# Context pieces of the first expert layer in later rounds, and the shared expert's residual and down one round further back

## The chip, the cores and the metric

The kernel runs on one core of one Trainium2 chip. The metric is the device time of one execution in microseconds, as the median of several runs. A profile of one execution is taken beside them; its span is counted from the first to the last instruction that it records.

## What is computed

The reference is a pair of two-layer networks, one after the other, on 256 tokens of width 1024. The first has in each layer a token mixer (attention and spatial gating) and a mixture of 64 experts, 8 for each token, beside a shared expert that every token passes through. The second has an attention layer, which also reads 256 context tokens, and a recurrent layer. Cut to what the change touches:

```python
# first network, expert layer, l = 0 and 1
hb = jax.nn.silu(xb @ w_gate[e]) * (xb @ w_up[e])
yb = (hb @ w_down[e]) * ws[:, None]            # for each expert e and its tokens xb
shared = (jax.nn.silu(xt @ ws_gate) * (xt @ ws_up)) @ ws_down
y = routed + shared
x = layer_norm(ALPHA * x + gate2 * y, ln2_g[l], ln2_b[l])

# second network, first layer: the context's queries, keys and values depend on ctx alone
hc = rmsnorm(ctx, norm1_g[0]) * (1.0 + csc1) + csh1
qkv = hc @ w_qkv
qc = rmsnorm(queries of qkv, q_gain); kc = rmsnorm(keys of qkv, k_gain); vc = values of qkv
```

All data are 32-bit. The weights of an expert are 3 MB: gate, up and down, 1 MB each.

## The kernel before

**Rounds.** An expert layer takes its 64 experts in 26 rounds (PLAN, line 23: one, two or three experts in each). The loop of moe_pe (from `for p, new, Q, ks in rounds(l)`) goes over p from -1 to 25, and `new` is p + 1. In each pass TensorE turns the hidden values of round p (L1697) and the selection of round `new` (L1705), multiplies the gathered tokens by the gate weights of `new` (the gate group, L1713), the hidden values of p by its down weights (the down group, L1742), the tokens by the up weights of `new` (the up group, L1713 again), adds the weighted rows of p into four PSUM banks that hold the layer's sum (L1810), and gathers tokens for a later pair of rounds (L229 on `rounded`, into banks 2 and 3). A round's gate, down and up group take the same time on TensorE whether it has one expert or three, but three times the weights.

**Weight loads.** moe_sp issues every load on SP's queue, in program order: for each pass the gate weights of `new`, the down weights of p, the up weights of `new`. Each load goes into the next slot of a ring (Slots.take, load at L323) of 10 slots of 1 MB in layer 0 and 11 in layer 1 (EXTRA). Before it issues, SP waits for the matmuls that read the slot's last weights. SP takes one after the other, so all that stands behind a waiting load waits too.

**Shared expert.** Its gate runs ahead of the rounds. In the pass with `new == SHARE` (12) SP loads ws_up and ws_down behind the up weights, and TensorE runs the shared up (L229 on `arena`), four transposes of the product (L1789), the residual ALPHA * x as eight matmuls into the four sum banks (L1795) and the shared down (L1643, sixteen). VectorE multiplies gate and up, scales ws_down by the layer's gate, and copies the turned product out of PSUM bank 3 ("shared hw"). The key ("shared", l) is signalled by the last down matmul; it frees ws_down's slot.

**Context pieces.** The second network's context work rides along in layer 0: each piece has a seat (p, x), where x = 0 is behind the gate group, 1 behind the up group and 2 inside the gather. PIECE_ROUNDS lists them. "rows" turns and normalizes the context; ("qkv", n) is one of six projections, with a load of 1 MB on SP (early_sp) in the same ring, 32 matmuls (L229 on `arena`), and on ScalarE a Square, a root and a copy, on VectorE a sum and a scaling in the next seat (n = 5, the values, has the copy alone); "keys" and "queries" are four transposes each (L1383 for queries) and a copy. When the last of them are done, POOL saves the context's queries, keys and values in HBM (moe_pool, L1548); layer 1 loads them again.

Of the kernel before, what the change touches and what calls it, by code (L numbers as in the profile page):

```python
# [27 lines left out]
SHARE = 12  # L28
# [204 lines left out]
def program(nc, D, out):  # L233
    ctx = ExitStack()
    with ctx:
# [89 lines left out]
        def freed(pe, old):  # L325
            for key in old:
                reach(pe, *at[key])

        def reach(pe, sem, n):

            if reached.get(sem, 0) < n:
                pe.wait_ge(sem, n)
                reached[sem] = n
# [949 lines left out]
        class ContextMemory:  # L1283
# [25 lines left out]
            def squares_of(self, i):  # L1309
# [1 line left out]

        CX = ContextMemory()
        PIECE_ROUNDS = {1: [("rows", 0), ("rows", 1), ("rows", 2)], 2: [("rows", 3), ("qkv", 4)], 3: [("keys", 0), ("keys", 1)],
                        6: [("qkv", 5)], 7: [("qkv", 0)], 9: [("queries", 0)], 10: [("qkv", 1)], 12: [("queries", 1)], 15: [("qkv", 2)],
                        16: [("queries", 2)], 17: [("qkv", 3)], 18: [("queries", 3)]}
        HEAD_ROUNDS = {}
        for a, p in enumerate((1, 3, 7, 10, 14, 16, 18, 21)):
            q = {3: 6, 7: 9, 10: 12}.get(p, p + 1)
# [274 lines left out]
        def moe_pe(pe, l):  # L1593
# [9 lines left out]
            def shared_half(name):  # L1603
                b, w = psum.of[name, l], weights.of["ws_" + name[7:], l].rearrange("p (k f) -> p k f", k=8)
                reach(pe, *at["ws_" + name[7:], l])
                for t in range(2):
                    ins = group(pe, b[:, t * 256:t * 256 + 256],
                                [(E.hv[:, k, t * 128:t * 128 + 128], w[:, k, :]) for k in range(8)])
                ins.then_inc(*made((name, l)))
# [28 lines left out]
            def down(wd):  # L1638
                wv = wd.rearrange("p (j d) -> p j d", j=2)
                for t in range(2):  # L1640
                    for nh in range(2):
                        for j in range(2):
                            ins = pe.matmul(psum.tiles[ACC + t * 2 + nh][:, :],  # L1643
                                            E.HX[:, 512 + j * 256 + t * 128:512 + j * 256 + t * 128 + 128],
                                            wv[:, j, nh * 512:nh * 512 + 512], start=False, stop=False)
                return ins
# [40 lines left out]
            for p, new, Q, ks in rounds(l):  # L1687
# [92 lines left out]
                if new == SHARE:  # L1780
                    _, old = psum.hold(p % 2, ("shared up", l), ("shared h", l, 1))
                    freed(pe, old)
                    b, old = psum.hold(3, ("shared turned", l), ("shared hw", l))
                    freed(pe, old)
                    shared_half("shared up")
                    for t in range(2):
                        reach(pe, *at["shared h", l, t])
                        for j in range(2):
                            ins = pe.transpose(b[:, j * 256 + t * 128:j * 256 + t * 128 + 128],  # L1789
                                               E.HA[:, 512 + t * 256 + j * 128:640 + t * 256 + j * 128], ident[:, :])  # L1790
                    ins.then_inc(*made(("shared turned", l)))
                    for t in range(2):
                        for nh in range(2):
                            o = t * 1024 + nh * 512
                            pe.matmul(psum.tiles[ACC + t * 2 + nh][:, :], E.scaled, XS[:, o:o + 512], start=False, stop=False)  # L1795
                    reach(pe, *at["shared hw", l])
                    down(weights.of["ws_down", l]).then_inc(*made(("shared", l)))
# [2281 lines left out]
        def tensor(pe):  # L4079
            reached.clear()  # L4080
            pump = pe_pump(pe)
            for l in range(2):
                mixer_pe(pe, pump, l)
                moe_pe(pe, l)
            attention_pe(pe, pump)
            mlp_pe(pe, pump, 0, 2)
            rwkv_pe(pe)
            mlp_pe(pe, pump, 1, 1)
# [264 lines left out]
```

## Time and profile before

| | |
|---|---|
| median of 3 runs | 2985.43 us (2981.14 to 2989.08) |
| profiled execution, its own time | 2987.12 us |
| its span | 2985.3 us |
| mean granted TensorE clock | 0.984 |
| busy: TensorE / its weight loads / VectorE / ScalarE / POOL | 2788.2 / 2054.2 / 1609.2 / 766.0 / 410.5 us |
| read from HBM | 710.06 MB, 239 GB/s over the span |
| loads of in_w_gate, in_w_up, in_w_down | 128 of 1 MB each |

The expert layers lie at about 280 to 790 us (layer 0) and 1044 to 1527 us (layer 1). Busy time of TensorE is modelled from the pipelined matmuls, so a busy TensorE is not one at its peak. In a timeline an arrow behind a row names what ended the engine's idle time before it, with the length of that idle time.

### The profile page before, as it was taken

How to read it: one execution, taken by the hardware profiler on the slowest of the kernel's cores; microseconds unless marked ns; L12 is line 12 of the kernel's file. 1: busy time of each engine (PE TensorE's matmuls, PEld its weight loads, DVE VectorE, ACT ScalarE, POOL GpSimd, SP SyncE). 2: the span in 40 equal slices, each digit the busy share in tenths (PEclk: the TensorE clock that was granted, in tenths of full speed). 3: DMA queues.
4: the chain of work that ended last, by engine and by line, in shares of the span. 5: the costliest groups of instructions: out<-in, count | busy, mean ns of one | idle time of the engine just before them, and what ended most of it. 6: DMA issues, size and time to landing. Idle time of an engine off the chain costs nothing.

```text
span 2985.3 us, 65359 instructions
## 1 busy us (share of the span) xinstructions
PE 2788.2 (93%) x27428; PEld 2054.2 (69%) x27428; DVE 1609.2 (54%) x2814; ACT 766.0 (26%) x1408; POOL 410.5 (14%) x341
## 2 busy tenths in 40 slices
PE   7999999988989999998989899999998999899998
PEld 5768666655677856655567588844577888888973
DVE  3845333333463654444436478798757445555555
ACT  0122212121112133223213422200044424443210
POOL 1000000000000000000000036400023302444630
PEclk9999999999999999999999999999999999999999
DMA  9946999999984599999974035485430023001443
GB/s 392 374 184 239 407 395 410 391 421 420 408 336 143 221 391 418 414 407 420 420 283 155 1 129 172 168 314 191 141 120 4 4 91 135 4 18 32 156 168 113
DMA packets 102416, 717.28 MB, mean 240 GB/s; under 512 B 11648, under 2 KB 11936, under 8 KB 17888
## 3 DMA queue, kind: packets, MB, share of 16 engines
q1 hardware_dynamic: 98448, 700.03, 59.9%
q0 software_dynamic: 3664, 12.96, 1.3%
q8 instruction: 220, 3.60, 0.5%
q14 instruction: 84, 0.69, 0.1%
HBM read 710.06 MB, written 2.88 MB: 239 GB/s over the span
## 4 chain that ended last, share of the span: by engine, by line
PE 75%; DVE 11%; DMA 9%; ACT 3%; issue 2%; SPq 0%; POOL 0%; DVEq 0%; ACTq 0%; POOLq 0%
PE ps L229 16%; PE ps L1713 10%; PE ps L2267 9%; PE ps L2292 8%; DMA arena<-in_w_up 6%; DVE arena L162 5%; PE ps L3245 5%; PE ps L1742 5%; PE ps L2938 3%; PE ps L1810 2%; ACT arena L145 2%; PE ps L2660 1%; DMA arena<-in_w_in 1%; DVE arena L166 1%; DMA arena<-in_w_down 1%
## 5 line engine op out<-in xcount | busy, mean ns | idle before, releaser
L145 ACT ACTIVATE arena<-ps 128x512 f32<-128x512 f32 (+3 forms) x527 | 265.7, 504 | 1291.1 <-PE ps L229 276.6
L162 POOL TENSOR_TENSOR arena<-arena 128x512 f32<-128x512 f32 (+1 forms) x288 | 377.9, 1312 | 826.5 <-DVE arena L162 284.5
L229 PE MATMUL ps<-arena 128*128 128x256 f32 x2112 | 474.6, 385 | 16.0 <-DMA arena<-in_w_in 5.3
L229 PEld LDWEIGHTS ps<-arena 128*128 128x128 f32 x2112 | 402.5, 192 | 85.8 <-issue 11.2
L1713 PE MATMUL ps<-arena 128*32 128x256 f32 (+2 forms) x5120 | 395.2, 393 | 44.8 <-DMA arena<-in_w_up 33.8
L1713 PEld LDWEIGHTS ps<-arena 128*32 128x32 f32 (+2 forms) x5120 | 248.3, 121 | 194.5 <-issue 95.0
L162 DVE TENSOR_TENSOR arena<-ps,arena 128x256 f32<-128x256 f32 (+3 forms) x416 | 203.8, 490 | 236.9 <-PE ps L3245 88.4
L162 DVE TENSOR_TENSOR arena<-arena 128x512 f32<-128x512 f32 (+6 forms) x473 | 293.9, 621 | 61.0 <-PE ps L2292 36.0
L2267 PE MATMUL ps<-arena 128*128 128x256 f32 (+1 forms) x1792 | 298.5, 328 | 2.2 <-DVE arena L162 1.5
L2292 PE MATMUL ps<-arena 128*128 128x512 f32 x672 | 293.1, 593 | 2.5 <-DVE arena L162 2.5
L2267 PEld LDWEIGHTS ps<-arena 128*128 128x128 f32 x1792 | 270.0, 191 | 29.7 <-DVE arena L171 3.3
L2292 PEld LDWEIGHTS ps<-arena 128*128 128x128 f32 x672 | 125.8, 190 | 156.1 <-issue 136.2
L3245 PE MATMUL ps<-arena 64*64 64x64 f32 x7168 | 200.1, 221 | 26.7 <-DVE arena L162 17.6
L166 DVE SCALAR_TENSOR_TENSOR arena<-arena,cond 128x1024 f32<-128x1024 f32 x140 | 213.4, 1524 | 21.3 <-DMA arena<-in_w_ada 13.8
L162 DVE TENSOR_TENSOR arena<-arena,ps 128x256 f32<-128x256 f32 (+3 forms) x177 | 83.3, 471 | 250.8 <-ACT arena L145 127.9
L3245 PEld LDWEIGHTS ps<-arena 64*64 64x64 f32 x7168 | 182.5, 135 | 44.1 <-DVE arena L162 22.7
L1742 PE MATMUL ps<-arena 128*32 128x512 f32 (+2 forms) x1280 | 189.7, 596 | 11.2 <-DMA arena<-in_w_down 8.4
L166 DVE SCALAR_TENSOR_TENSOR arena<-ps,arena,gates 128x512 f32<-128x512 f32 x104 | 78.0, 750 | 209.2 <-PE ps L1742 209.2
L1742 PEld LDWEIGHTS ps<-arena 128*32 128x32 f32 (+2 forms) x1280 | 55.9, 117 | 113.9 <-issue 110.5
L145 ACT ACTIVATE rounded<-arena 128x512 fp32r<-128x512 f32 x100 | 63.1, 631 | 273.4 <-DVE arena L166 273.4
L1810 PE MATMUL ps<-rounded 128*128 128x512 f32 x400 | 118.7, 421 | 9.5 <-issue 4.8
L171 DVE TENSOR_SCALAR arena<-ps,mod 128x256 f32<-128x256 f32 x120 | 65.2, 543 | 103.1 <-PE ps L229 92.6
(292 smaller groups left out, 2908.4 us busy)
## 6 DMA issues: line engine op xcount, KB each, us to landing
arena<-in_w_gate SPq DMA_DIRECT2D x128, 1024.0 KB, 12.7
arena<-in_w_up SPq DMA_DIRECT2D x128, 1024.0 KB, 13.9
arena<-in_w_down SPq DMA_DIRECT2D x128, 1024.0 KB, 12.8
arena<-in_mlp SPq DMA_DIRECT2D x80, 1024.0 KB, 4.8
arena<-in_w_ada SPq DMA_DIRECT2D x48, 1024.0 KB, 13.1
arena<-in_ada SPq DMA_DIRECT2D x48, 1024.0 KB, 5.1
arena<-in_w_in SPq DMA_DIRECT2D x30, 1024.0 KB, 12.9
arena<-in_w_rkv SPq DMA_DIRECT2D x20, 1024.0 KB, 4.9
```

What stands on the lines that cost most here:

```text
L145: self.e.activation(out, in_, func, bias=bias, scale=scale, **more).then_inc(*self.done(key))
L162: self.e.tensor_tensor(out, a, b, op).then_inc(*self.done(key))
L166: self.e.scalar_tensor_tensor(out, a, s, b, op0, op1).then_inc(*self.done(key))
L171: self.e.tensor_scalar(out, a, *more).then_inc(*self.done(key))
L229: ins = pe.matmul(out, a, b, start=start and i == 0, stop=stop and i == len(pairs) - 1)
L1713: ins = pe.matmul(psum.of["gu", l, new][o:o_, i_ * 256:i_ * 256 + 256], xe[:, k, new % 2 * 128 + o:new % 2 * 128 + o_], w[i_].rearrange("p ...
L1742: ins = pe.matmul(bb[o:o_, :], E.HTT[:, j * 128 + o:j * 128 + o_], w[:, j, nh * 512:nh * 512 + 512], start=j == 0, stop=j == 1)
L1810: ins = pe.matmul(psum.tiles[ACC + t * 2 + nh][:, :], E.ST[p % 2][:, t * 128:t * 128 + 128], y_[:, nh * 512:nh * 512 + 512], start=p == 0 ...
L2267: ins = pe.matmul(psum.of["p", l, i, p][:, 0:m.n], hidden_left(l, i, p, j), m.moving(p, j), start=j == 0, stop=j == 3)
L2292: ins = pe.matmul(psum.of["p", l, "out", s, p][:, :], a, b, start=j == 0, stop=j == 15)
L2938: ins = pe.matmul(b[:, c * 256:c * 256 + 256], w[:, k, c * 128:c * 128 + 128], src[:, k, :], start=k == 0, stop=k == 7)
L3245: yield pe.matmul(b[other(o) if cross else o, a, :], lhs[o, a, :], rhs[o, a, :], start=start and a == 0, stop=stop and a == 7)
```

## The change

In layer 0 no context piece stands in rounds 4 to 9 any more; projections stand in rounds 10, 13, 15, 17 and 19, and the queries a round behind each. In both layers the residual and the shared down move from the pass with `new == SHARE` to the next one, behind that pass's up group; the shared up and the four transposes stay.

```diff
         PIECE_ROUNDS = {1: [("rows", 0), ("rows", 1), ("rows", 2)], 2: [("rows", 3), ("qkv", 4)], 3: [("keys", 0), ("keys", 1)],
-                        6: [("qkv", 5)], 7: [("qkv", 0)], 9: [("queries", 0)], 10: [("qkv", 1)], 12: [("queries", 1)], 15: [("qkv", 2)],
-                        16: [("queries", 2)], 17: [("qkv", 3)], 18: [("queries", 3)]}
+                        10: [("qkv", 5)], 13: [("qkv", 0)], 14: [("queries", 0)], 15: [("qkv", 1)], 16: [("queries", 1)],
+                        17: [("qkv", 2)], 18: [("queries", 2)], 19: [("qkv", 3)], 20: [("queries", 3)]}
...
                     ins.then_inc(*made(("shared turned", l)))
+                if new == SHARE + 1:
                     for t in range(2):
                         for nh in range(2):
                             o = t * 1024 + nh * 512
                             pe.matmul(psum.tiles[ACC + t * 2 + nh][:, :], E.scaled, XS[:, o:o + 512], start=False, stop=False)
                     reach(pe, *at["shared hw", l])
                     down(weights.of["ws_down", l]).then_inc(*made(("shared", l)))
```

TensorE in layer 0, from the shared up on, before (L229 with `arena` is the shared up, L1789 the transposes, L1795 the residual, L1643 the shared down, L1810 the adds, L1713 gate and up, L1742 down):

```order
L229 MATMUL ps<-arena 128x256 x16
L1789 MATMUL ps<-ident,arena 128x128 x4
L1795 MATMUL ps<-XS,arena 128x512 x4
L1643 MATMUL ps<-arena 128x512 x8
L1810 MATMUL ps<-rounded 128x512 x4
L229 MATMUL ps<-rounded 128x256 x16
L1810 MATMUL ps<-rounded 128x512 x4
L1697 MATMUL ps<-ident,arena 128x128 x2
L1705 MATMUL ps<-ident,arena 128x128 x2
L1713 MATMUL ps<-arena 32x256 x32
L1383 MATMUL ps<-ident,arena 128x128 x4
L1742 MATMUL ps<-arena 32x512 x16
```

The same place in the changed kernel, where L1796 is the residual and L1811 the adds:

```order
L229 MATMUL ps<-arena 128x256 x16
L1789 MATMUL ps<-ident,arena 128x128 x4
L1811 MATMUL ps<-rounded 128x512 x4
L229 MATMUL ps<-rounded 128x256 x16
L1811 MATMUL ps<-rounded 128x512 x4
L1697 MATMUL ps<-ident,arena 128x128 x2
L1705 MATMUL ps<-ident,arena 128x128 x2
L1713 MATMUL ps<-arena 32x256 x32
L1742 MATMUL ps<-arena 32x512 x16
L1713 MATMUL ps<-arena 32x256 x32
L1796 MATMUL ps<-XS,arena 128x512 x4
L1643 MATMUL ps<-arena 128x512 x8
```

The residual and the down went behind the whole gate, down and up groups of the next pass, and the queries piece (L1383) left that pass. (The order counts an instruction once that the trace shows as two.)

SP in layer 0, from the last up load of round 13 on, before (L1558 reads which expert comes next; L323 ISA carries the wait for the slot):

```order
L323 DMA arena<-in_w_up 128x2048
L1558 TENSOR_LOAD flags
L1558 ISA x2
L323 ISA
L323 DMA arena<-in_w_gate 128x2048
L1558 TENSOR_LOAD flags
L1558 ISA x2
L323 ISA
L323 DMA arena<-in_w_down 128x2048
```

and in the changed kernel:

```order
L323 DMA arena<-in_w_up 128x2048
L1558 TENSOR_LOAD flags
L1558 ISA x2
L323 ISA
L323 DMA arena<-in_w_gate 128x2048
L323 DMA arena<-in_wqkv 128x2048
L1558 TENSOR_LOAD flags
L1558 ISA x2
L323 ISA
L323 DMA arena<-in_w_down 128x2048
```

The gate load is that of round 14, ten loads behind ws_down; a projection's load now stands behind it. The order of the expert loads themselves is the same.

## Rows read from the trace of the kernel before

**Rows 1.** Windows: busy us of each engine, granted clock, DMA share and throughput.
```profile
core 0: us, PE busy (x) PEld busy (x) DVE busy (x) ACT busy (x) POOL busy (x), PEclk, DMA share, GB/s
384.00:480.00 96.00, 95.05 (x770) 64.77 (x772) 38.97 (x80) 20.10 (x34) 0.00 (x0) 1.00 0.98 393
...
534.00:546.00 12.00, 12.00 (x152) 6.83 (x155) 4.41 (x8) 3.06 (x5) 0.00 (x0) 1.00 0.63 240
546.00:786.00 240.00, 209.36 (x1962) 132.81 (x1950) 82.11 (x162) 43.37 (x73) 2.13 (x4) 0.95 1.01 420
...
1280.00:1292.00 12.00, 12.00 (x164) 6.40 (x166) 5.25 (x9) 2.47 (x5) 0.00 (x0) 1.00 0.86 331
1292.00:1520.00 228.00, 207.44 (x1982) 128.36 (x1978) 97.92 (x207) 69.84 (x124) 0.00 (x0) 0.97 1.01 420
660.00:666.00 6.00, 2.82 (x28) 1.59 (x32) 0.00 (x0) 0.00 (x0) 0.00 (x0) 0.50 1.02 426
```

**Rows 2.** Timeline of TensorE: start, us, operation, [idle before <- what ended it].
```profile
663.18 6.24 PE L1713 MATMUL ps<-arena 128*32 128x256 f32 x64 [7.22 <-DMA arena<-in_w_up]
...
786.61 3.64 PE L1742 MATMUL ps<-arena 128*32 128x512 f32 x32 [0.71 <-DMA arena<-in_w_down]
...
1519.51 3.64 PE L1742 MATMUL ps<-arena 128*32 128x512 f32 x32 [2.23 <-DMA arena<-in_w_down]
```

**Rows 3.** Waits of SP's queue, 280 to 800 us: total, times, longest.
```profile
SPq L323 <- PE ps L1643: 10.7, 1, 10.7
```

**Rows 4.** Timeline of SP in layer 0; x3 is three issues in that stretch.
```profile
515.04 6.30 SPq L323 DMA_DIRECT2D arena<-in_w_up  x3
532.76 0.34 SPq L323 DMA_DIRECT2D arena<-in_w_gate  x1
540.58 2.54 SPq L323 DMA_DIRECT2D arena<-in_w_down  x3
```

**Rows 5.** Timeline of TensorE in layer 0: a projection, then the shared expert.
```profile
404.82 7.17 PE L229 MATMUL ps<-arena 128*128 128x256 f32 x32
...
522.12 3.60 PE L1795 MATMUL ps<-XS,arena 128*128 128x512 f32 x8
525.56 7.03 PE L1643 MATMUL ps<-arena 128*128 128x512 f32 x16
532.02 1.49 PE L1810 MATMUL ps<-rounded 128*128 128x512 f32 x4
...
536.71 3.66 PE L1713 MATMUL ps<-arena 128*32 128x256 f32 x64
...
544.35 3.64 PE L1713 MATMUL ps<-arena 128*32 128x256 f32 x64
```

**Rows 6.** The loads of in_w_gate, issue to landing.
```profile
DMA to landing us min/median/max: 4.8/12.7/22.8
```

**Rows 7.** Timeline of VectorE in layer 0: the copy of the turned hidden values.
```profile
524.64 0.69 DVE L186 COPY arena<-ps 128x512 f32<-128x512 f32 x1
```

**Rows 8.** Timeline of TensorE in layer 1: residual, adds, gate and up group.
```profile
1267.11 3.60 PE L1795 MATMUL ps<-XS,arena 128*128 128x512 f32 x8
...
1277.01 1.49 PE L1810 MATMUL ps<-rounded 128*128 128x512 f32 x4
...
1281.69 3.66 PE L1713 MATMUL ps<-arena 128*32 128x256 f32 x64
...
1289.33 3.64 PE L1713 MATMUL ps<-arena 128*32 128x256 f32 x64
```

**Rows 9.** Timeline of SP in layer 1.
```profile
1265.99 0.34 SPq L323 DMA_DIRECT2D arena<-in_w_gate  x1
1277.76 9.26 SPq L323 DMA_DIRECT2D arena<-in_w_down  x3
```

**Rows 10.** Timeline of POOL: its save of the context, and the next layer's tables.
```profile
650.87 0.54 POOL L1548 DMA_DIRECT2D kept<-arena  x1 [394.41 <-ACT arena L145]
...
798.33 0.55 POOL L965 DMA_DIRECT2D routing<-in_router_w  x1 [131.65 <-DVE XS L171]
```

## The prediction

> **What bounds the kernel now.** I went from the page's forty slices (TensorE and the DMA engines both nearly full in the two expert layers) to windows of DMA throughput, then to the waits of TensorE and of SP. In layer 0's rounds 12 to 24 and in layer 1 the DMA engines move 420 GB/s for 240 and for 228 us, share 1.01, while TensorE has 30 and 20 us free [rows 1]. TensorE waits there for weights: 7.22 us before one up group, and still at the last down group of each layer [rows 2]. So the weight stream sets the end of both layers, and a load of 1 MB (1.049 MB at 420 GB/s) costs 2.50 us of it, whichever round it is in. What can change is the time in which that stream runs dry. Two places are not full before: rounds 6 to 10 of layer 0 (393 GB/s over 96 us), where TensorE is busy 95.05 of 96 us, and a stretch just behind the shared expert in each layer (240 and 331 GB/s over 12 us) [rows 1]. The cause of the latter is on SP. It issues all weight loads in order, each when its ring slot is free, and it waits once for the shared down matmuls (L1643), 10.7 us [rows 3]: the slot of ws_down is the one that the next free load needs [rows 4].
>
> **Part 1, context pieces.** Two projections (one load, 32 matmuls of 7.17 us in all [rows 5], one Square and one copy on ScalarE, or the copy alone, small VectorE work) leave rounds 6 and 7 and come back in rounds 13 to 19; a third changes its number only, in round 10. The queries pieces are four transposes without a load.
> - *Bytes:* two loads, 5.0 us, leave early rounds and come back later in the same stream. Net 0 at the layer's end.
> - *TensorE:* 14.4 us leave 384 to 480 us. There the stream carries 393 x 96 / 1049 = 36 loads; with two fewer it needs 34 x 2.50 = 85 us, TensorE 95.1 - 14.3 = 81 us. TensorE then frees slots faster than the stream fills them, and the idle of the stream goes: 96 x (1 - 393/420) = 6.2 us. **Term: -6.2 us.** It can't be more (all the idle there is), nor a loss; the other bound is 0, if slots still come late.
> - *Where they land:* TensorE is busy 209.36 of 240 us between 546 and 786 us [rows 1]; 14.4 us more leave 16 free. That cover is what makes them cost nothing; without it they would cost up to 14.4 us.
> - *Other engines:* ScalarE and VectorE are busy 20 and 39 us of the 96, 43 and 82 of the 240 [rows 1]: nothing. POOL's save of the context keys and values waits for the last piece and goes from 651 to about 710 us; its next instruction is at 798 us [rows 10], so nothing.
>
> The Trainium skill, "DMA: Bandwidth & Descriptors", section Specifications, gives about 358 GB/s of HBM for one core. By that limit 393 GB/s would hold no idle to win, the -6.2 would be 0, the idle of 5.1 us below 4.0, and the sum about +24 us; the trace disagrees, with 420 GB/s over 240 us [rows 1].
>
> **Part 2, residual and down a round later, both layers.** The eight residual and sixteen down matmuls are not removed, only run behind the next round's up. Before, from the first residual matmul (522.12) to SP's next issue (532.76) it is 10.6 us [rows 4, 5]; 1267.11 to 1277.76 in layer 1 [rows 8, 9]. VectorE's copy of the turned hidden values ends at 525.33 [rows 7], 3.2 us after the residual could start, and was covered; now half of a gather behind it needs the same PSUM bank (3) and waits for it: 4 matmuls of adding and half a gather take 2.1 us, so 1.1 us are lost.
>
> *Layer 0.* The ring has 10 slots, and between ws_down and round 14's gate load (one expert) lie exactly nine loads: gate, down, up of rounds 13, 12, 13. So that gate load takes ws_down's slot, and everything behind it on SP waits with it: the projection of round 13, three down loads, the next up. Now down runs behind the up group of round 13, which itself needs the last load that SP could issue. The stream therefore must run dry: up group 3.6 us [rows 5], 10.6 us to SP's issue, and 4.8 - 2.5 = 2.3 us of start and finish of a load (shortest landing of 1 MB less its bytes) [rows 6], 16.5 us. Before, the idle there is 12 x (1 - 240/420) = 5.1 us [rows 1]. **Term: 16.5 - 5.1 = +11.4 us.** Less isn't possible, as each piece follows from the one before; more is, if TensorE reaches that up group late or slow.
>
> *Layer 1.* Eleven slots: the gate load takes ws_up's, and the first of three down loads takes ws_down's; it is issued at 1277.76 now [rows 9]. In the changed kernel the adds behind the transposes start 9.9 us earlier (1267.1 for 1277.01), less the 1.1 above; the up group of round 13 then ends at 1289.33 + 3.64 - 8.8 = 1284.2, and SP issues at 1284.2 + 10.65 = 1294.85. The second down load follows 2.5 us of stream later; before, it was issued when the gate group of round 13 was done, 1281.69 + 3.66 = 1285.35 [rows 8]. The stream is late by 1294.85 + 2.5 - 1285.35 = **+12.0 us**, and has no idle to make that up (420 GB/s to 1520 us). Bounds: 0, if a lead of the ring hid it, and 14.6, the same without the 2.5 us of idle that was there.
>
> **Sum:** -6.2 + 11.4 + 12.0 = +17.2 us. The profiled execution took 2987.1 us, so 3004.3; it lies 1.7 above the median of the runs, 2985.4, which gives 3002.6, rounded to 3003.
>
> **Rivals.**
> - *A, faster: TensorE is what counts.* TensorE gives up 14.4 us in rounds where it is 99% busy, and has free time where the pieces land; if the ring held enough loads in flight over the shared section, the wait on ws_down's slot would be hidden and layer 0 would end up to 14.4 us earlier: 2971. It decides if SP's issue of round 14's gate load doesn't wait for L1643, or if the stream isn't dry then. For it: TensorE's share. Against: SP waited for that very group already, and the stream was dry after it [rows 1, 3]. 0.11.
> - *B, no change: layer 1 hides its share.* From 1292 to 1520 us TensorE is busy 207 of 228 us [rows 1], so most of its weights are there in time, and the ring may have a lead which absorbs 12 us; then -6.2 + 11.4 = +5.2, 2991, within 0.3%. Against: the stream is full over the same 228 us, and at their end TensorE waits 2.23 us for down weights [rows 2], so a lead that is used up has to be waited for later. 0.13.
> - *C, slower still: a cold TensorE.* Between 660 and 666 us the granted clock was 0.50, the lower level (1.2 GHz), after a wait of 7.22 us, and that up group took 6.24 us for 3.66 [rows 1, 2, 5]. If TensorE now waits that long for the up group that down stands behind, the stream's dry time grows by 2.6 us in each layer; with no early gain, 11.4 + 12.0 + 5.2 = +28.6, 3014. Against: TensorE has the adds, the gather, the gate and the down group to do ahead of it, some 15 us of work while its last loads arrive, so a wait as long as that isn't likely. 0.08. The Trainium skill, "TensorE: Matmul & The Clock Gate", Part 1, says that the throttled state is the default and activity releases it; by that rule a longer wait also slows the work behind it, and the trace agrees at 663 us.
>
> That the change does nothing is excluded: the rows of TensorE's order, in the section on the change, have the residual and down behind the next up group.
>
> **The numbers.** Forecast 0.68, A 0.11, B 0.13, C 0.08. The range runs from just below B, 2990, to 3011: the forecast without the early gain is 3009, and 2 us are for spread between runs; that leaves out A and most of C. About 0.3%, 9 us, is what a measurement of this kernel can tell from no change: faster 0.11 (A), same 0.13 (B), slower 0.76 (forecast and C).
>
> **What would show it.** In the changed trace: rounds 6 to 10 of layer 0 at 420 GB/s, ending some 11 us earlier; SP waiting for L1643 about 30 us in layer 0 in place of 10.7 (the adds, the gather, and round 13's gate, down and up groups now come between, some 19 us); the stream dry for about 16 us there and 14 us in layer 1, where it was 5.1 and 2.5; the end of layer 0's last down group about 5 us later and of layer 1's about 17. If SP's wait is as long as that and the layer's end doesn't move, the stream wasn't the bound and B's reason holds in both layers; if rounds 6 to 10 are still below 400 GB/s, the first term is wrong.

## The result and the profile after

The changed kernel takes **3006.7 us**, median of 4 runs (3003.47 to 3009.34), against 2985.24 of the kernel before beside it: ratio 1.0072, 95% interval 1.0056 to 1.0088, so 21.5 us slower. The forecast was 3003, 17.2 slower. The profiled execution has a span of 3002.6 us and a time of its own of 3004.4.

Windows of the changed kernel (columns as in [rows 1]): rounds 6 to 10, then in each layer the stretch behind the shared expert and the rounds after it.

```profile
384.00:480.00 96.00, 96.00 (x844) 63.12 (x847) 40.27 (x81) 16.86 (x30) 0.00 (x0) 1.00 1.01 420
522.00:546.00 24.00, 21.29 (x136) 11.14 (x129) 3.89 (x7) 2.77 (x5) 0.00 (x0) 0.93 0.20 75
546.00:786.00 240.00, 210.24 (x1891) 138.25 (x1891) 80.09 (x158) 48.37 (x77) 2.13 (x4) 0.96 1.01 420
1286.00:1310.00 24.00, 23.80 (x161) 12.61 (x160) 5.51 (x10) 3.37 (x6) 0.00 (x0) 1.00 0.33 124
1310.00:1520.00 210.00, 184.87 (x1753) 115.94 (x1751) 90.34 (x193) 65.35 (x117) 0.00 (x0) 0.97 1.01 421
```

The first line is the gain: 420 GB/s where there were 393 [rows 1], so the 6.2 us of idle are gone. The second and fourth are the loss. Put as time without any transfer, layer 0 has 24 x (1 - 75/420) = 19.7 us (before 5.1) and layer 1 has 24 x (1 - 124/420) = 16.9 (before 2.5). Behind both holes the stream runs at 420 again and has no idle with which to make anything up.

The waits of SP's queue, 280 to 800 us (total, times, longest):

```profile
SPq L323 <- PE ps L1643: 30.9, 1, 30.9
```

One wait for the shared down, as before [rows 3], but 30.9 us long and not 10.7. In layer 1 it is 27.9. The timeline of SP shows what stands behind it:

```profile
504.64 6.29 SPq L323 DMA_DIRECT2D arena<-in_w_up  x3
542.61 0.34 SPq L323 DMA_DIRECT2D arena<-in_w_gate  x1
542.99 0.43 SPq L323 DMA_DIRECT2D arena<-in_wqkv  x1
544.17 2.53 SPq L323 DMA_DIRECT2D arena<-in_w_down  x3
...
1304.15 2.56 SPq L323 DMA_DIRECT2D arena<-in_w_down  x3
```

From the last of the three up loads (510.59) to 542.61 nothing is issued; then the gate load, the projection, the down loads follow at once [rows 4 for before]. What TensorE does in that time, from the shared expert's transposes on:

```profile
510.98 0.89 PE L1789 MATMUL ps<-ident,arena 128*128 128x128 f32 x4 [0.57 <-DVE arena L162]
...
514.62 1.21 PE L229 MATMUL ps<-rounded 128*128 128x256 f32 x8 [0.88 <-DVE arena L186]
...
517.13 3.66 PE L1713 MATMUL ps<-arena 128*32 128x256 f32 x64
520.61 3.62 PE L1742 MATMUL ps<-arena 128*32 128x512 f32 x32
526.93 5.00 PE L1713 MATMUL ps<-arena 128*32 128x256 f32 x64 [2.71 <-DMA arena<-in_w_up]
531.87 3.70 PE L1796 MATMUL ps<-XS,arena 128*128 128x512 f32 x8
535.40 7.03 PE L1643 MATMUL ps<-arena 128*128 128x512 f32 x16
```

The circle closes in these rows: the up group waits 2.71 us for the last load that SP could issue; the residual and the down follow it; the down's end (535.40 + 7.03 = 542.43) frees the slot; SP issues at 542.61. The chain of waits that ended last goes the same way (start, us, what):

```profile
510.59 16.20 DMA arena<-in_w_up
526.80 0.14 issue
526.93 5.00 PE ps L1713 x64
531.94 3.63 PE ps L1796 x8
535.57 6.88 PE ps L1643 x16
...
542.61 4.79 DMA arena<-in_w_gate
```

Loads, then three groups of TensorE, then a load: from 526.9 to 542.6 us the stream moves 1 GB/s, and the three groups that fill that time are all that the next load waits for.

Where the time came from, by stages of the two profiles (the last adds of a layer are L1803 before, L1804 now, and run right behind its last down group): layer 0's last adds start 9.3 us later (790.18 before, 799.47 now), of which 1.1 were there when its rounds began, so the layer itself lost 8.2. Its parts give 14.6 (19.7 - 5.1) less 6.2 = 8.4. Layer 1's last adds start at 1544.69, before at 1523.08: 21.6 later. Its rounds began 8.1 later, so it lost 13.5; the hole alone gives 16.9 - 2.5 = 14.4. The 21.6 at the end of layer 1 agree with the medians; at the ends of the two layers the forecast had about 5 and 17. In these two executions the rest of the program then was 4 us shorter, though nothing was changed there; why is not shown, so a difference of that size between stages of single profiles should not be read closely.

### The profile page after: what moved, and what is told of

Read it like the earlier page. It is cut to its first block, busy times and chain, and to the rows that moved or that the text cites. A ratio compares the mean times of both kernels' runs of the same rounds, so it can differ in the third digit from the quotient of the medians.

```text
span 3002.6 us, 65356 instructions
## 1 busy us (share of the span) xinstructions
PE 2793.6 (93%) x27428; PEld 2058.1 (69%) x27428; DVE 1610.1 (54%) x2814; ACT 765.4 (25%) x1408; POOL 409.6 (14%) x341
## 4 chain that ended last, share of the span: by engine, by line
PE 72%; DMA 13%; DVE 10%; ACT 2%; issue 2%; SPq 1%; POOL 0%; DVEq 0%; ACTq 0%; POOLq 0%
PE ps L229 15%; PE ps L2268 9%; PE ps L1713 9%; DMA arena<-in_w_up 9%; PE ps L2293 8%; DVE arena L162 5%; PE ps L3246 5%; PE ps L1742 4%; PE ps L2939 3%; DMA arena<-in_w_down 2%; ACT arena L145 2%; PE ps L1811 2%; PE ps L2661 1%; DVE arena L166 1%; PE ps L3678 1%
## 5 line engine op out<-in xcount | busy, mean ns | idle before, releaser
L229 PE MATMUL ps<-arena 128*128 128x256 f32 x2112 | 475.1, 385 | 14.8 <-DMA arena<-in_w_in 4.2
L229 PEld LDWEIGHTS ps<-arena 128*128 128x128 f32 x2112 | 403.0, 192 | 84.8 <-issue 11.2
L1713 PE MATMUL ps<-arena 128*32 128x256 f32 (+2 forms) x5120 | 393.5, 392 | 52.0 <-DMA arena<-in_w_up 39.6
L1713 PEld LDWEIGHTS ps<-arena 128*32 128x32 f32 (+2 forms) x5120 | 252.7, 121 | 197.3 <-issue 102.6
L3246 PE MATMUL ps<-arena 64*64 64x64 f32 x7168 | 200.1, 221 | 25.2 <-DVE arena L162 17.9
L1742 PE MATMUL ps<-arena 128*32 128x512 f32 (+2 forms) x1280 | 197.5, 622 | 17.1 <-DMA arena<-in_w_down 14.3
L1742 PEld LDWEIGHTS ps<-arena 128*32 128x32 f32 (+2 forms) x1280 | 57.9, 121 | 125.5 <-issue 122.6
L1811 PE MATMUL ps<-rounded 128*128 128x512 f32 x400 | 118.2, 420 | 9.3 <-issue 4.7
L186 DVE COPY arena<-ps 128x256 f32<-128x256 f32 (+3 forms) x126 | 66.4, 527 | 96.4 <-PE ps L1061 30.7
```

The costliest lines, as they stand in the source:

```text
L186: self.e.tensor_copy(out, a).then_inc(*self.done(key))
L229: ins = pe.matmul(out, a, b, start=start and i == 0, stop=stop and i == len(pairs) - 1)
L1713: ins = pe.matmul(psum.of["gu", l, new][o:o_, i_ * 256:i_ * 256 + 256], xe[:, k, new % 2 * 128 + o:new % 2 * 128 + o_], w[i_].rearrange("p ...
L1742: ins = pe.matmul(bb[o:o_, :], E.HTT[:, j * 128 + o:j * 128 + o_], w[:, j, nh * 512:nh * 512 + 512], start=j == 0, stop=j == 1)
L1811: ins = pe.matmul(psum.tiles[ACC + t * 2 + nh][:, :], E.ST[p % 2][:, t * 128:t * 128 + 128], y_[:, nh * 512:nh * 512 + 512], start=p == 0 ...
L3246: yield pe.matmul(b[other(o) if cross else o, a, :], lhs[o, a, :], rhs[o, a, :], start=start and a == 0, stop=stop and a == 7)
```

## The experiments

All were timed against the kernel before on the same chip, in two batches (its median 2986.49 for the first four, 2987.33 for the others). "The theory": the weight stream is the bound, the held slot of ws_down dries it in each layer, and the early projections give some 6 us back. A, B and C are the rivals of the prediction. Differences in us are those of the medians, ranges behind them those of the ratio's interval.

**Only the context pieces.** The rows of `PIECE_ROUNDS` as in the change, the shared expert as before.

```diff
-                        6: [("qkv", 5)], 7: [("qkv", 0)], 9: [("queries", 0)], 10: [("qkv", 1)], 12: [("queries", 1)], 15: [("qkv", 2)],
-                        16: [("queries", 2)], 17: [("qkv", 3)], 18: [("queries", 3)]}
+                        10: [("qkv", 5)], 13: [("qkv", 0)], 14: [("queries", 0)], 15: [("qkv", 1)], 16: [("queries", 1)],
+                        17: [("qkv", 2)], 18: [("queries", 2)], 19: [("qkv", 3)], 20: [("queries", 3)]}
```

> Context pieces as in the change, residual and down where they were before. Theory (the weight stream counts): the early idle of the stream goes, 6.2 us, and the dry time behind the shared expert stays at 5.1 us in layer 0 and 2.5 us in layer 1: 2985.2 - 6.2 = 2979, between 2976 and 2983. Rival A (TensorE counts): 14.4 us of matmuls leave a full stretch, 2971. In the profile, rounds 6 to 10 of layer 0 at 420 GB/s, SP's wait for L1643 about 11 us.

Measured: 2978.33 us (2973.29 to 2987.19), ratio 0.9975 [0.9963, 0.9987], some 8 us faster (4 to 11), where 6.2 was expected. Its windows and its SP waits:

```profile
384.00:480.00 96.00, 96.00 (x847) 62.44 (x846) 40.23 (x82) 16.12 (x29) 0.00 (x0) 1.00 1.01 420
546.00:576.00 30.00, 30.00 (x257) 19.92 (x256) 11.05 (x19) 10.30 (x16) 0.00 (x0) 1.00 1.01 419
```

```profile
SPq L323 <- PE ps L1643: 21.4, 2, 10.7
```

The idle of 6.2 us is won and kept. The projections that land in round 13 and later cost next to nothing here: 419 GB/s over 546 to 576 us, and over 546 to 786 us 417 where there were 420, which is 1.7 us. Rival A wanted the full 14.4 us; it falls.

**Only the residual and the down.** The line `if new == SHARE + 1:` as in the change, the pieces as before.

> Residual and down a round later in both layers, context pieces where they were before. Theory: the stream is dry 14.6 us longer in layer 0 and 14.4 us longer in layer 1, as in the changed kernel's profile, with no early gain against it: 2985.2 + 26 to 29 = 3011 to 3014 (by the prediction's own terms, 11.4 and 12.0, 3009). Rival B (the ring's lead hides layer 1's share): about 2985.2 + 14 = 2999. If moving the down work back did nothing by itself, 2985.

Measured: 3011.44 us (3009.56 to 3012.88), ratio 1.0085 [1.0070, 1.0099], 25 us slower (21 to 30): the time is inside the 3011 to 3014 expected, the difference just below its 26 to 29. It can't choose between the prediction's own terms (23.4 in all) and the larger ones of the profile (29).

```profile
SPq L323 <- PE ps L1643: 57.6, 2, 29.7
```

The wait is in both layers. With the first experiment, -8 + 25 = +17 against +21.5 for the whole change: the two parts add, within their intervals. B (2999 here, without the early gain) falls. This run also shows layer 0's hole with the up group that the down stands behind at full speed, here with the window round the hole:

```profile
539.38 3.66 PE L1713 MATMUL ps<-arena 128*32 128x256 f32 x64
534.00:564.00 30.00, 27.44 (x192) 15.62 (x184) 7.68 (x16) 3.46 (x6) 0.00 (x0) 1.00 0.42 170
```

That group doesn't wait and takes 3.66 us at a granted clock of 1.00, where the change has a wait of 2.71 and 5.00, and the stream is still dry for 30 x (1 - 170/420) = 17.9 us, against 19.7 in the change.

**The residual and the down in layer 1 alone.** `SHARE + l` is SHARE in layer 0 and SHARE + 1 in layer 1; the pieces as before.

```diff
                     ins.then_inc(*made(("shared turned", l)))
+                if new == SHARE + l:
                     for t in range(2):
```

> Residual and down a round later in layer 1 alone, all else as before. Theory: layer 1's stream is dry for 14 us longer and the layer's end is that much later: 2985.2 + 12 to 14.5 = 2997 to 3000. Rival B (the lead of the ring absorbs it): 2985 to 2988, with the end of layer 1 unmoved.

Measured: 3001.89 us (2995.0 to 3004.12), ratio 1.0051 [1.0036, 1.0066], 15 us slower (11 to 20), a little above what the theory said. So the lead of the ring, on which B rested, can hide a few us of layer 1's 14.4 at the most.

```profile
SPq L323 <- PE ps L1643: 40.5, 2, 29.8
```

40.5 is 10.7 of layer 0 and 29.8 of layer 1.

**The slot held, no matmul moved.** The kernel before, with one key of one load changed: ws_down's slot counts as free only after the first adds of the next pass.

```diff
-                    load(sp, ("ws_down", l), ("shared", l), D["ws_down"][l])
+                    load(sp, ("ws_down", l), ("added", l, SHARE, 0), D["ws_down"][l])
```

> The kernel before, with one key changed: ws_down's ring slot counts as free only when round 12's first add has been issued, behind round 13's up group. No matmul and no load moves. Theory (the held slot is the cost): the stream is dry until about 551 us in place of 542 in layer 0 and 11 to 12 us longer in each layer, 2985.5 + 20 to 25 = 3006 to 3011. Rival (the place of the matmuls costs): 2985.

Measured: 3009.52 us (3007.1 to 3017.29), ratio 1.0083 [1.0068, 1.0097], 22 us slower. SP's timeline and two windows, one of each layer:

```profile
517.34 6.31 SPq L323 DMA_DIRECT2D arena<-in_w_up  x3
551.63 0.34 SPq L323 DMA_DIRECT2D arena<-in_w_gate  x1
```

```profile
534.00:552.00 18.00, 18.00 (x205) 10.97 (x204) 5.67 (x10) 3.47 (x6) 0.00 (x0) 1.00 0.21 88
1286.00:1304.00 18.00, 18.00 (x164) 10.05 (x166) 3.98 (x8) 2.54 (x5) 0.00 (x0) 1.00 0.54 223
```

This is the plainest test of the mechanism. TensorE's order is that of the kernel before, the engine is busy every microsecond of both windows at the full clock, and the kernel still loses 22 us (20 to 29), what the move of the residual and the down cost by itself in the second experiment, as far as these runs can tell (25, 21 to 30): late issues alone cost it. It also shows that a stretch in which TensorE is 100% busy can be where the time is lost, since the loads that are missing there are missed later:

```profile
564.72 5.34 PE L1742 MATMUL ps<-arena 128*32 128x512 f32 x32 [4.38 <-DMA arena<-in_w_down]
```

In the kernel before, this down group started at 556.13 without a wait.

**ws_down loaded a pass later.** In the changed kernel ws_down is loaded a pass later, behind the next up weights, and VectorE's scaling of it (`gated_rows`) goes with it. The slot is then asked for when the down is near.

```diff
                     load(sp, ("ws_up", l), ("shared up", l), D["ws_up"][l])
+                if new == SHARE + 1:
                     load(sp, ("ws_down", l), ("shared", l), D["ws_down"][l])
...
                     reach(pe, *at["shared hw", l])
+                    reach(pe, *at["ws_down scaled", l])
...
-                    gated_rows(do, dve, weights.of["ws_down", l], ("ws_down", l))
                     dve.wait_ge(*at["shared turned", l])
                     do.cp(E.HX[:, 512:1024], psum.of["shared turned", l][:, :], ("shared hw", l))
+                if new == SHARE + 1:
+                    gated_rows(do, dve, weights.of["ws_down", l], ("ws_down", l), ("ws_down scaled", l))
```

> The changed kernel, but ws_down is loaded a round later, behind round 13's up weights, and scaled a round later by VectorE, so that no load waits for the down matmuls. Theory (the held ring slot is the whole cost): the stream is not dry in either layer, the 19.7 and 16.9 us of the changed kernel go, 3006.7 - 36 = 2971, between 2968 and 2976, below the kernel before. Rival (the later place of the down work on TensorE costs by itself, through the waits for VectorE or the late matmuls): it stays near 3000 or above. SP has no wait for L1643 longer than 2 us.

Measured: 2984.57 us (2979.55 to 2988.68), ratio 0.9995 [0.9986, 1.0004]. That is 22 us below the change, as much as it had lost, but 13 above the 2971 that I had expected, and outside its range of 2968 to 2976. Windows, SP's timeline, two of SP's waits between 535 and 558 us, and TensorE's timeline of this kernel (L1644 is the shared down, L1743 the down group):

```profile
480.00:546.00 66.00, 56.73 (x484) 36.61 (x481) 21.96 (x42) 7.06 (x13) 0.00 (x0) 1.00 1.01 419
548.00:560.00 12.00, 12.00 (x72) 8.08 (x72) 3.57 (x5) 2.46 (x4) 0.00 (x0) 1.00 0.73 265
480.00:786.00 306.00, 271.65 (x2458) 174.89 (x2458) 102.50 (x197) 58.39 (x94) 2.13 (x4) 0.97 1.00 409
```

```profile
538.29 0.34 SPq L323 DMA_DIRECT2D arena<-in_w_down  x1
546.14 11.12 SPq L323 DMA_DIRECT2D arena<-in_w_up  x3
```

```profile
SPq L323 <- PE ps L1644: 7.2, 1, 7.2
SPq L323 <- PE ps L229: 6.1, 1, 6.1
```

```profile
546.01 7.14 PE L229 MATMUL ps<-arena 128*128 128x256 f32 x32
553.08 3.64 PE L1743 MATMUL ps<-arena 128*32 128x512 f32 x32
```

I had expected no wait for the shared down above 2 us; there is one of 7.2, as ws_down's slot is the one that the down load at 538.29 takes, ten loads behind it. But so many loads are under way by then that the stream doesn't run dry: the hole behind the shared expert is gone (419 GB/s to 546 us). A smaller one has come a little later: three up loads take SP 11.12 us to issue, since TensorE, without a gap, does the projection of round 13 (7.14 us) before the down group of that pass, and SP waits 6.1 us for that projection (L229), whose slot the second up load takes. From 480 to 786 us the stream's idle is 306 x (1 - 409/420) = 8 us; the kernel before has 5.1 there and 6.2 in rounds 6 to 10. In layer 1 another 2 us are idle behind the shared expert's rounds (416 GB/s from 1310 to 1520 us). That is 10 of the 13 us. The next two experiments are to show whether it is the projection's place.

**The same with the pieces of before.**

> As e3_late_ws_down (down a round later, ws_down loaded a round later), but with the context pieces where they were before. If the dry time behind the shared expert is what the late load saves, 5.1 + 2.5 us go: 2985.5 - 7.6 = 2978. Theory after e3 (the stretch from round 10 to 16 is one where TensorE is the other bound, so the idle of the stream moves on to where the ring is full): little, 2980 to 2985.

Measured: 2985.59 us (2979.78 to 2994.51), ratio 0.9999 [0.9989, 1.0009]. This is just above the 2980 to 2985 expected. With the projections early the late load wins nothing over the kernel before; rounds 6 to 10 are at 393 GB/s again. But against the second experiment, which has the same pieces and the same place of the down, it takes some 26 us away.

**The same with the projections two rounds later.**

```diff
-                        10: [("qkv", 5)], 13: [("qkv", 0)], 14: [("queries", 0)], 15: [("qkv", 1)], 16: [("queries", 1)],
-                        17: [("qkv", 2)], 18: [("queries", 2)], 19: [("qkv", 3)], 20: [("queries", 3)]}
+                        10: [("qkv", 5)], 15: [("qkv", 0)], 16: [("queries", 0)], 17: [("qkv", 1)], 18: [("queries", 1)],
+                        19: [("qkv", 2)], 20: [("queries", 2)], 21: [("qkv", 3)], 22: [("queries", 3)]}
```

> As e3_late_ws_down, but the four projections in rounds 15, 17, 19 and 21 in place of 13, 15, 17 and 19. Theory: in e3 TensorE had no free time from 499 to 600 us and the stream idled about 8 us there with the ring full; 7.2 us of matmuls taken out of round 13 give most of that back: 5 to 7 us below e3_late_ws_down, 2978 to 2980. Rival (the idle has another cause, or TensorE becomes the bound in rounds 19 to 22): no change, 2984.

Measured: 2979.55 us (2971.99 to 2984.57), ratio 0.9973 [0.9963, 0.9982], some 7 us below the one with projections from round 13 on (0.0022 between the two ratios), as expected.

```profile
548.00:560.00 12.00, 12.00 (x112) 8.84 (x108) 5.23 (x10) 2.78 (x5) 0.00 (x0) 1.00 0.99 399
480.00:786.00 306.00, 275.11 (x2471) 174.52 (x2470) 105.71 (x203) 58.21 (x94) 2.14 (x4) 0.97 1.01 416
```

399 in place of 265 GB/s, and 306 x (1 - 416/420) = 3 us of idle in place of 8. So it was the projection's place.

**Those later projections with the shared expert of before.** The edit is the table alone, with the shared expert and its loads as in the kernel before.

> As e1_context_only (down where it was), but the projections in rounds 15, 17, 19 and 21. Theory: the stream's idle behind the shared expert (5.1 us) stays, the idle in rounds 13 to 16 beyond it (1 to 2 us in e1) goes: 2976 to 2979, against 2978.3 for e1. Rival (TensorE becomes the bound in rounds 19 to 22): 2980 or above.

Measured: 2981.18 us (2975.91 to 2986.16), ratio 0.9978 [0.9968, 0.9988], the same as the first experiment's 0.9975. The time is above the 2976 to 2979 expected, on the side of the rival (TensorE the bound in rounds 19 to 22). The profile doesn't show that rival: over 546 to 786 us the stream runs at 420 GB/s, 417 in the first experiment, so the 1.7 us of idle went, and these runs can't tell so little. With the old place of the down, rounds 13 and 14 had room for the projection.

The best versions are this one, the first and the one before: 0.9973 to 0.9978, which these runs can't tell apart. All are faster than the kernel before; the whole change is not.

## Why the prediction was right, and where it was off

- **The early gain, -6.2 us: right.** 420 GB/s in 384 to 480 us, in the change and in the first experiment; that one was 8 us faster in all. TensorE was still busy through that stretch (96.00 of 96 us) and waited for weights only behind it (3.37 us, up to 492.18), so the slots came in time, as the term wants, though no time of TensorE came free there. By the figure of 358 GB/s, which the prediction set against this term, there would have been nothing to win. The Trainium skill, "DMA: Bandwidth & Descriptors", section Bandwidth, says that a core whose neighbour is idle reaches 425 GB/s with 16 MB, and that about 358 is the share when both cores of a memory domain stream; this program runs on one core, and 420 GB/s over 240 us agree.
- **The held slot, both layers: right.** SP waits 30.9 and 27.9 us ("about 30" for layer 0); the key alone, without any move on TensorE, costs 22 us. Rivals A and B, by which the wait would have cost less, are out.
- **Layer 0's dry time: the term that was mis-sized.** Of the 16.5 us, the 10.6 from the residual to SP's issue came to 10.74. The up group took 4.94 us to the residual's start, not 3.6: it ran after a wait of 2.71 us, and the granted clock over its five microseconds was 0.72, so part of it was at the lower of the two levels (1.2 and 2.4 GHz). That is rival C's mechanism in small, on the one group where the prediction had looked for it, with 1.3 us and not 2.6. The "start and finish of a load", forecast at 2.3, came to 19.7 - 4.94 - 10.74 = 4.0. I had taken the shortest landing less its bytes; the larger part of the 4.0, some 2.4 us, lies ahead of the up group, while the last loads thin out, and some 1.6 behind SP's issue (rows in the section on the hardware). So the term is +14.6 and not +11.4.
- **Layer 1's: the other term that was mis-sized.** +14.4 and not +12.0, close to the bound of 14.6. SP issued at 1304.15, less the 8.1 us that the layer began later 1296.05, forecast 1294.85, so 1.2 us late. Of these, 1.0 was there at the shared expert's transposes (1275.54, before 1266.38, 8.1 and 1.0 later): the up group ahead of the shared up took 5.35 us after a wait of 2.33, at a granted clock of 0.68, where before it took 3.66 after 0.18. The copy's wait was 1.23 and not 1.1. The other 1.2 us of the hole I can't place.
- **The 1.1 us lost to VectorE's copy: right**, 0.88 us in layer 0 and 1.23 in layer 1.
- **The projections' landing, free of cost: right for the change and for the first experiment, for a reason that the prediction had only in part.** It counted TensorE's free time over 240 us (30 us for 14.4). The late load shows that the place within that stretch decides: right behind the moved shared down, TensorE has no gap, and a projection there delays the slots.
- **The sum:** -6.2 + 14.6 + 14.4 = +22.8, and +21.5 measured, with an interval from 16.7 to 26.3 us. The forecast's +17.2 lies in that interval too, so it is the windows of the profile, and not the median, that put the miss in the two holes, each forecast too small.

The slow up group is a small part: in the second experiment it ran at 3.66 us without a wait, layer 0 was dry for 17.9 us and not 19.7, and the kernel still lost 25. Left open: the 1.2 us of layer 1's hole, and whether the moved matmuls cost a few us beside the held slot (25 us against 22, with intervals that overlap).

## What to carry to other kernels

When one queue issues all loads in order into a ring of slots, the last reader of a slot is part of the load schedule: before moving a consumer back, find the load that takes its slot, and count what stands behind that load. If the consumer must run later, load its operand later too; that took the loss away here, though not the whole wait. In these runs a hole in the stream that was the bound cost its full length, the thinning out before it and the restart behind it included, and a busy TensorE over the hole was no cover.

## What the runs showed of the hardware

Running dry and starting again cost more than a single load had shown: 4.0 us beside the bytes, against 2.3 from the shortest landing. The stretches before the up group's start at 526.93 and those after the issue at 542.61:

```profile
524.00:524.50 0.50, 0.23 (x4) 0.00 (x0) 0.21 (x1) 0.00 (x0) 0.00 (x0) 1.00 0.58 246
524.50:525.00 0.50, 0.00 (x0) 0.00 (x0) 0.50 (x1) 0.00 (x0) 0.00 (x0) 1.00 0.42 147
525.00:526.90 1.90, 0.00 (x0) 0.00 (x0) 1.43 (x3) 0.63 (x1) 0.00 (x0) 0.84 0.17 69
...
542.60:543.60 1.00, 1.00 (x8) 0.86 (x7) 0.00 (x0) 0.00 (x0) 0.00 (x0) 1.00 0.24 33
543.60:544.10 0.50, 0.50 (x6) 0.50 (x6) 0.00 (x0) 0.00 (x0) 0.00 (x0) 1.00 0.43 49
544.10:544.60 0.50, 0.50 (x6) 0.50 (x5) 0.00 (x0) 0.26 (x1) 0.00 (x0) 1.00 0.83 246
544.60:546.00 1.40, 1.40 (x10) 1.21 (x9) 0.59 (x2) 0.87 (x2) 0.00 (x0) 1.00 0.98 415
```

The last loads thin out over some three microseconds, 246, 147 and 69 GB/s, before TensorE can start on them: measured against 420 GB/s, about 2.1 us are lost in these rows and the rest of the 2.4 just ahead of them. After the issue two microseconds pass before the stream is at its rate, with about 1.6 us lost. And whether TensorE is slow after a wait can't be read from the wait's length alone. Two down groups of layer 1 of the changed kernel, both with 32 matmuls of one form:

```profile
1315.41 3.64 PE L1742 MATMUL ps<-arena 128*32 128x512 f32 x32 [2.14 <-DMA arena<-in_w_down]
1539.42 5.34 PE L1742 MATMUL ps<-arena 128*32 128x512 f32 x32 [2.02 <-DMA arena<-in_w_down]
```

The longer wait left the group at 3.64 us, at a granted clock of 1.00; the shorter one came with 5.34, at 0.68, a mean between the two levels.
